# A hybrid decoder layer, projection stage: the weight load is issued one step later, the weight is prepared one step sooner

## The chip, the cores and the metric

The kernel runs on one core of a Trainium2 chip. A core has five engines with an instruction queue each: PE (TensorE, matrix products), DVE (VectorE), ACT (ScalarE), POOL (GpSimd) and SP (SyncE, which here only issues DMAs). Engines meet only through semaphores: an instruction that waits holds up everything behind it in its own queue. The metric is the device time of one execution in microseconds (us).

## The reference, cut to what matters

The program computes one layer of a decoder for a prompt of 2048 tokens and for 8 sample tokens. The stage that is changed computes the input projection of all tokens, and beside it the scores of the 8 sample queries against their past keys:

```python
xn = rmsnorm(x, p['g_pre_mix'])
proj = xn @ p['w_in']                      # (T, 1024) @ (1024, 2048)
q, k, v, u = jnp.split(proj, [ATT_WIDTH, 2 * ATT_WIDTH, 3 * ATT_WIDTH], axis=-1)
...
# samples: 8 queries, each against 64 pages of 128 keys from the paged cache
k_past = cache_k[l][page_table].reshape(bs, n_past, N_ATT_HEADS, HEAD_DIM)
z = jnp.einsum('bqhd,bkhd->bhqk', q, k_past) * (HEAD_DIM ** -0.5)
```

After it the layer does an S5 state space model, stick-breaking attention, an output mix and a gated feed-forward part. Those stages are in the program and in its time; the change does not touch them.

## The kernel before, in words

`project_all` (L122) is the first of five stages; each ends in a barrier of all engines, so what follows starts when the slowest engine of this one is done. Two streams of work run through the stage side by side.

**The weight stream.** The list `W` (L173 to L178) has NW = 40 steps, numbered n = 0 to 39. Steps 0 to 11 take one 1024x128 column block of w_in for q, k or u and multiply it with the first half of the tokens; steps 12 to 27 take two of the eight row blocks of v each; steps 28 to 39 take q, k and u again for the second half. Steps 16 to 23 also bring in the second half of x: PE transposes a tile of it at the end of a step (`turn`), ACT and DVE split it (`high`, `low`). A product in full float32 precision is made of three fast ones, so a weight is split before use. A weight passes through four hands:

- `load_w(n)`, SP, L253: DMA of 512 KB from w_in into one of WS = 3 buffers. It waits until `low_w(n - 3)` has read that buffer.
- `prepare_w(n)`, ACT, L403 and L407: scales the weight by the gain (8 instructions of 128x128 for q, k, u; 2 of 128x512 for v) and writes the rounded high part `wh`.
- `low_w(n)`, DVE, L519: writes the low part `wl`, weight minus high part, and signals `w_lo`.
- PE waits for `w_lo` of step n (L743) and multiplies (L788 for q, k, u; L763 for v). ACT copies the products out (`copy_out`, L429) and issues their stores.

**The key stream.** The samples' scores need 512 pages of keys, handled as 256 pairs k. SP loads a pair (two DMAs, L266) into one of KR = 6 buffers of `Kr`; POOL multiplies it by the query (L353), or DVE does for each fifth pair (L525); DVE adds up over the head dimension (`total`, L535) and signals `k_summed`. SP may load pair k + 6 only when `total(k)` is done: `sp.wait_ge(k_summed, k - KR + 1)` at L264, with its argument k + 6.

**How they are woven.** Every engine writes its queue in a loop over n, and takes the pairs `k_steps(n)` of step n inside it. The table `share` gives 10 or 11 pairs to each of the steps 0 to 11 and 28 to 32, 5 or 6 to the steps 12 to 15 and 24 to 27, 2 or 3 to the steps 16 to 23, 3 or 4 to the steps 33 to 38, and none to step 39. In the kernel before, SP begins step n with `load_w(n + 3)` and goes on with the loads of pairs k + 6 for the pairs k of step n. DVE does the totals of step n and then `low_w(n + 2)`. ACT copies out the products of step n and then does `prepare_w(n + 2)`.

**The tables for the next stage.** DVE also builds the tables of the state space model between steps: `widen` after step 29, `copy_lam` after step 30, `angles` after 32, `powers` and `copy_c` after 35, `tables` after 37. PE turns the raw values for them: L797 (it waits for `widen`) after its step 30, and L804 (it waits for `copy_lam`) after its step 32.

Of the kernel before, what the change touches and what calls it, by code (L numbers as in the profile page):

```python
# [84 lines left out]
WS = 3  # L85
# [36 lines left out]
def project_all(nc, ctx, A, keep, pre):  # L122
# [55 lines left out]
    NW = len(W)  # L178
# [38 lines left out]
    T_AT = {"widen": W1 + 1, "lam": W1 + 2, "angles": W1 + 4, "powers": W1 + 6, "c": W1 + 7, "rest": W1 + 9}  # L217
# [13 lines left out]
    with nc.Block() as block:  # L231

        @block.sync
        def _(sp):
            def load_x(g):
                if g >= XS:
                    sp.wait_ge(turned, g - XS + 1)
                sp.dma_start(xt[0:rows(g), g % XS, :], x_p[g - 1] if g else A["x_sample"].rearrange("b o d -> (b o) d")
                             ).then_inc(x_loaded[g % XS], 16)

            def load_w(n):
                x, i, cs = W[n]
                if n >= WS:
                    sp.wait_ge(w_lo, n - WS + 1)
                    if with_samples(n - WS):
                        used(sp, n - WS)
                if x == "v":
                    src = w_in[:, 2 * i:2 * i + 2, w_col[x]:w_col[x] + AW]
                    dst = w[:, n % WS, :].rearrange("p (k c) -> p k c", k=2)
                else:  # L250
                    src = w_in[:, :, w_col[x] + i * P:w_col[x] + (i + 1) * P]
                    dst = w[:, n % WS, :].rearrange("p (k c) -> p k c", k=KD)
                sp.dma_start(dst, src).then_inc(w_loaded[n % WS], 16)  # L253

            def load_k(k):
                if k >= NPAIR:
                    return
                b, n = k // PPS, k % PPS
                low = NPG - (n + 1) * 2
                _, ids = nc.values_load_multi_w_load_instructions(  # L260
                    table[0:1, b, low:low + 2], engines=[mybir.EngineType.SP], min_val=0, max_val=NPAGES - 1,
                    skip_runtime_bounds_check_because="DVE has put every id of the table between 0 and the last page")
                if k >= KR:
                    sp.wait_ge(k_summed, k - KR + 1)  # L264
                for j, page in enumerate(ids[::-1]):
                    sp.dma_start(Kr[:, k % KR, j, :], cache_k[bass.ds(page, 1)].rearrange("o s c -> s (o c)")).then_inc(k_loaded[k % KR], 16)  # L266

            def spread_q(b):
                if b >= 2:
                    sp.wait_ge(k_summed, (b - 1) * PPS)  # L270
                sp.dma_start(q_wide[:, b % 2, :], A["qs"][b:b + 1, :].to_broadcast([P, AW])).then_inc(q_loaded[b % 2], 16)

            def store_z(b):
                sp.wait_ge(k_summed, (b + 1) * PPS)
                sp.dma_start(A["zs"][b], zs[:, b % 2].rearrange("p h r -> p (h r)")).then_inc(z_stored[b % 2], 16)

            load_x(0)
            sp.dma_start(table_in, A["page_table"][:, :].rearrange("(o b) r -> o b r", o=1)).then_inc(table_loaded, 16)
            with nc.allow_non_contiguous_dma(reason="a gain per partition"):
                sp.dma_start(gT[:], A["g_pre_mix"].rearrange("o (k p) -> p (o k)", p=P)).then_inc(g_loaded, 16)  # L280
            sp.dma_start(wq, w_in[:, :, 0:AW]).then_inc(wq_loaded, 16)
            for g in (1, 2, 3):
                load_x(g)
            load_w(0)
            sp.wait_ge(table_ready, 1)
            for g in (4, 5, 6):
                load_x(g)
            load_w(1)
            for k in range(2):
                load_k(k)  # L290
            for g in (7, 8):
                load_x(g)
            load_w(2)
            sp.wait_ge(qs_stored, 16)
            spread_q(0)
            spread_q(1)
            for k in range(2, KR):
                load_k(k)
            for n in range(NW):
                if n + WS < NW:  # L300
                    load_w(n + WS)
                for g in prepared_in(n):
                    if 10 <= g <= 13:
                        load_x(g + 3)
                for k in k_steps(n):
                    load_k(k + KR)
                    if k % PPS == PPS - 1:
                        store_z(k // PPS)
                        if k // PPS + 2 < NS:
                            spread_q(k // PPS + 2)  # L310
                if n in (3, 4, 5, 6):
                    load_x(n + 6)
                if n == V0:
                    for j, x in enumerate(("lam_re", "lam_im")):
                        sp.dma_start(raw[:, j, :], A[x][0].rearrange("(a t) p -> a (t p)", t=2)).then_inc(params, 16)
                    sp.dma_start(ldt[:], A["log_dt"][0].rearrange("(a t) -> a t", t=2)).then_inc(params, 16)
                    for j, x in enumerate(("c_re", "c_im")):
                        for half in range(2):
                            sp.dma_start(c_raw[:, j, :, half * NP:(half + 1) * NP],
                                         A[x][0].rearrange("g c p -> (g c) p").rearrange("(j q) p -> q j p", q=P)).then_inc(bc_loaded, 16)  # L320
                    for j, x in enumerate(("b_re", "b_im")):
                        sp.dma_start(b_raw[:, j], A[x][0].rearrange("g p c -> (g p) c").rearrange("(a q) c -> q a c", q=P)).then_inc(bc_loaded, 16)
                    with nc.allow_non_contiguous_dma(reason="512 values"):
                        sp.dma_start(dT[:], A["d_skip"][0].rearrange("g c -> c g")).then_inc(bc_loaded, 16)
            for j in range(2):
                sp.wait_ge(z_stored[j], 16 * (NS // 2))
                sp.wait_ge(kt_stored[j], 16 * len(K_TURNS) // 2)
            for e in range(EV):
                sp.wait_ge(ev_stored[e], 16 * len(range(e, len(PRODUCTS), EV)))
            sp.wait_ge(s_stored, 32)  # L330
# [44 lines left out]
        def _(act):  # L375
# [89 lines left out]
                    prepare_w(g // 2 - 1)  # L465
            for n in range(NW):
                x, i, cs = W[n]
                if V0 + QT <= n < V0 + 3 * QT:
                    g = 9 + n - (V0 + QT)
                    if g == 9:  # L470
                        for d in range(4):
                            square(g + d)
                    high(g)
                    if 10 <= g <= 13:
                        square(g + 3)
                for p in FIRST_P[n]:
                    copy_out(p)
                    if n and PRODUCTS[p][1] in "qu" and PRODUCTS[p - 1][1] == "k" and PRODUCTS[p - 2][1] == "k":
                        j = K_TURNS.index(p - 1)
                        copy_keys(j - 1)  # L480
                        copy_keys(j)
                if n == V0 - 1:
                    copy_sample_rows(0, A["k_sample"][0, :, 0].rearrange("b h d -> b (h d)"))
                if n == V0 + QT:
                    copy_sample_rows(1, A["v_sample"][0, :, 0].rearrange("b h d -> b (h d)"))
                if n == T_AT["angles"] + 1:
                    act.wait_ge(ang_ready, 1)
                    act.activation(sc[:], ang[:], ACT.Sin).then_inc(sines, 1)
                if n >= 1:
                    prepare_w(n + 2)  # L490
            j = len(K_TURNS) - 1
            copy_keys(j - 1)
            copy_keys(j)
# [2 lines left out]
        def _(dve):  # L496
# [172 lines left out]
            for g in range(1, 9):  # L669
# [3 lines left out]
                if g in (4, 6, 8):  # L673
                    low_w(g // 2 - 2)
            for n in range(NW):
                steps = list(k_steps(n))
                preps = list(prepared_in(n))
                for g in preps:
# [4 lines left out]
                    total(k)  # L683
                for g in preps:
                    low(g)
                if n >= 1:
                    low_w(n + 2)
                if n == T_AT["widen"]:
                    widen()
                if n == T_AT["lam"]:  # L690
# [12 lines left out]
        def _(pe):  # L703
# [36 lines left out]
            for n in range(NW):  # L740
# [49 lines left out]
                if n and W[n - 1][0] == "k":  # L790
                    j = K_TURNS.index(FIRST_P[n - 1][0])
                    turn_keys(j)
                    turn_keys(j + 1)
                if n == T_AT["widen"] + 1:
                    pe.wait_ge(ldt_wide, 1)
                    for j in range(3):
                        last = pe.transpose(bank[:, 0, j * PAIRS:(j + 1) * PAIRS], raw[:, j, :], ident[0:PAIRS, 0:PAIRS])  # L797
                    last.then_inc(lam_turned, 1)
                if n == T_AT["lam"] + 2:
                    pe.wait_ge(bc_loaded, 16 * 7)  # L800
                    pe.wait_ge(lam_copied, 1)
                    for j in range(2):
# [1893 lines left out]
```

## Time and profile before

| | us |
|---|---|
| median of 3 executions | 3799.34 |
| lowest, highest | 3794.87, 3800.41 |
| the profiled execution, its own time | 3794.87 |
| its span | 3793.2 |
| projection stage, from start to the barrier | about 0 to 704 |
| PE, DVE, ACT, POOL busy over the whole span | 88%, 50%, 40%, 28% |

The page of the profile cuts the span into 40 slices of 94.8 us; each digit is the busy share of a slice in tenths. The projection stage is the first seven and a half:

```profile
PE   6666767667999999999779979999999999999998
DVE  5888797894332233323145545534553455345542
ACT  3222423205665666656333334423442344223332
POOL 5999698633333333333101110000000000000000
DMA  7999798714446654564444543343334333433333
```

Over the whole program PE is the busy engine. In the first 700 us it is not: POOL and the DMA engines stand near nine tenths, DVE near eight, PE near six.

### The profile page before, as it was taken

How to read it: one execution, taken by the hardware profiler on the slowest of the kernel's cores; microseconds unless marked ns; L12 is line 12 of the kernel's file. 1: busy time of each engine (PE TensorE's matmuls, PEld its weight loads, DVE VectorE, ACT ScalarE, POOL GpSimd, SP SyncE). 2: the span in 40 equal slices, each digit the busy share in tenths (PEclk: the TensorE clock that was granted, in tenths of full speed). 3: DMA queues.
4: the chain of work that ended last, by engine and by line, in shares of the span. 5: the costliest groups of instructions: out<-in, count | busy, mean ns of one | idle time of the engine just before them, and what ended most of it. 6: DMA issues, size and time to landing. Idle time of an engine off the chain costs nothing. (4 is left out here: it accounts for less than half of the span.)

```text
span 3793.2 us, 48151 instructions
## 1 busy us (share of the span) xinstructions
PE 3348.2 (88%) x14713; PEld 2293.3 (60%) x14713; DVE 1883.2 (50%) x2584; ACT 1518.0 (40%) x2479; POOL 1074.2 (28%) x929
## 2 busy tenths in 40 slices
PE   6666767667999999999779979999999999999998
PEld 4444555533444444444268857778777877777777
DVE  5888797894332233323145545534553455345542
ACT  3222423205665666656333334423442344223332
POOL 5999698633333333333101110000000000000000
PEclk8778888778999999999879989999999999999999
DMA  7999798714446654564444543343334333433333
GB/s 248 314 307 300 245 303 263 106 34 121 145 148 174 177 156 146 163 192 148 156 168 138 150 120 97 92 149 104 92 93 151 100 96 104 139 115 124 123 112 113
DMA packets 527291, 590.68 MB, mean 156 GB/s; under 512 B 82457, under 2 KB 338521, under 8 KB 526507
## 3 DMA queue, kind: packets, MB, share of 16 engines
q1 hardware_dynamic: 491704, 562.35, 49.0%
q10 hardware_dynamic: 35224, 25.46, 2.1%
q8 instruction: 96, 1.57, 0.2%
q14 instruction: 91, 0.74, 0.1%
q0 software_dynamic: 176, 0.56, 0.1%
HBM read 525.77 MB, written 61.38 MB: 155 GB/s over the span
## 5 line engine op out<-in xcount | busy, mean ns | idle before, releaser
L2322 PE MATMUL ffn_bank<-ffn_xh,ffn_wh 128*128 128x512 f32 x1408 | 557.9, 396 | 18.6 <-DVE ffn_wl L2536 18.2
L353 POOL TENSOR_TENSOR project_Kr<-project_Kr,project_q_wide 128x1024 f32<-128x1024 f32 x205 | 545.9, 2696 | 65.4 <-DMA project_Kr<-in_cache_k_dram 65.1
L2322 PE MATMUL ffn_bank<-ffn_xl,ffn_wh 128*128 128x512 f32 x1408 | 549.5, 390 | 0.0
L2322 PE MATMUL ffn_bank<-ffn_xh,ffn_wl 128*128 128x512 f32 x1408 | 548.8, 390 | 0.0
L1525 DVE SCALAR_TENSOR_TENSOR att_X<-att_X,att_bank 128x512 f32<-128x512 f32 (+2 forms) x320 | 192.9, 610 | 521.1 <-ACT att_X L1430 520.0
L1385 POOL TENSOR_TENSOR att_S<-att_S,att_X 128x512 f32<-128x512 f32 (+3 forms) x256 | 283.0, 1106 | 339.8 <-PE att_bank L1625 317.9
L2279 POOL TENSOR_TENSOR ffn_st<-ffn_st,kept_eps 128x1 f32<-128x1 f32 x16 | 4.9, 307 | 1216.1 <-ACT ffn_stage L2520 1119.9
L535 DVE TENSOR_REDUCE project_zs<-project_Kr 128x16 f32<-128x1024 f32 x256 | 303.1, 1216 | 84.9 <-POOL project_Kr L353 83.0
L2322 PEld LDWEIGHTS ffn_bank<-ffn_xh,ffn_wh 128*128 128x128 f32 x1408 | 264.9, 188 | 95.2 <-DVE ffn_wl L2536 31.0
L2322 PEld LDWEIGHTS ffn_bank<-ffn_xh,ffn_wl 128*128 128x128 f32 x1408 | 264.9, 188 | 56.4
L2322 PEld LDWEIGHTS ffn_bank<-ffn_xl,ffn_wh 128*128 128x128 f32 x1408 | 265.2, 188 | 52.4
L1620 PE MATMUL att_bank<-att_X,att_negtri 128*128 128x512 f32 (+3 forms) x640 | 289.7, 534 | 1.3 <-DVE att_X L1525 1.3
L2540 DVE TENSOR_TENSOR ffn_wdl<-ffn_wdf,ffn_wdh 128x1024 fp32r<-128x1024 f32 x88 | 107.5, 1226 | 333.5 <-ACT ffn_wdh L2446 333.5
L1428 ACT ACTIVATE att_X<-att_bank 128x512 f32<-128x512 f32 (+2 forms) x320 | 170.7, 533 | 241.9 <-PE att_bank L1609 223.9
L1625 PE MATMUL att_bank<-att_S,att_negones 128*128 128x512 f32 (+3 forms) x576 | 254.7, 524 | 0.0
L2573 DVE TENSOR_SCALAR ffn_conv<-ffn_gbuf,ffn_prm 128x512 f32<-128x512 f32 x88 | 48.1, 547 | 387.6 <-issue 203.1
L788 PE MATMUL project_bank<-project_xh,project_wh 128*128 128x512 f32 x384 | 167.2, 435 | 81.5 <-DVE project_wl L519 79.0
L2446 ACT ACTIVATE ffn_wdh<-ffn_wdf 128x1024 fp32r<-128x1024 f32 x88 | 92.8, 1059 | 344.5 <-PE ffn_bank L2424 315.2
L2536 DVE TENSOR_TENSOR ffn_wl<-ffn_stage,ffn_wh 128x1024 fp32r<-128x1024 f32 x176 | 215.1, 1222 | 30.5 <-ACT ffn_wh L2441 29.5
L2424 PE MATMUL ffn_bank<-ffn_wdh,ffn_hh 128*128 128x512 f32 x704 | 218.9, 393 | 11.6 <-DVE ffn_wdl L2540 9.5
L2424 PE MATMUL ffn_bank<-ffn_wdl,ffn_hh 128*128 128x512 f32 x704 | 218.2, 391 | 0.0
L2441 ACT ACTIVATE ffn_wh<-ffn_stage 128x1024 fp32r<-128x1024 f32 x176 | 185.8, 1056 | 80.8 <-PE ffn_bank L2322 65.0
(360 smaller groups left out, 6116.2 us busy)
## 6 DMA issues: line engine op xcount, KB each, us to landing
project_Kr<-in_cache_k_dram SPq DMA_DIRECT2D x512, 256.0 KB, 4.0
att_Vr<-in_cache_v_dram SPq DMA_DIRECT2D x512, 256.0 KB, 3.4
ffn_wdf<-in_w_down_dram SPq DMA_DIRECT2D x108, 512.0 KB, 3.4
ffn_stage<-in_w_gate_dram SPq DMA_DIRECT2D x89, 512.0 KB, 3.9
ffn_stage<-in_w_up_dram SPq DMA_DIRECT2D x88, 512.0 KB, 4.5
project_w<-in_w_in_dram SPq DMA_DIRECT2D x40, 512.0 KB, 6.0
project_xt<-in_x_prompt_dram SPq DMA_DIRECT2D x16, 512.0 KB
att_qf<-qT_dram SPq DMA_DIRECT2D x64, 128.0 KB, 3.6
```

The costliest lines, as they stand in the source:

```text
L353: pool.tensor_tensor(Kr[:, k % KR], Kr[:, k % KR], q_wide[:, b % 2, None, :].to_broadcast([P, 2, AW]), ALU.mult).then_inc(k_pool, 1)
L535: dve.tensor_reduce(zs[:, b % 2, :, 2 * n:2 * n + 2].rearrange("p h r -> p r h"), Kr[:, k % KR].rearrange("p k (h d) -> p k h d", h=H), AX ...
L788: last = pe.matmul(out, at(a, k), b[:, c % 2, k, :], start=(k == 0 and z == 0), stop=(k == KD - 1 and z == 2))
L1385: pool.tensor_tensor(new[:, r:], old[:, r:], x[:, r:], ALU.add).then_inc(s_part, 1)
L1428: act.activation(x, bank[:, s % NZ, cols(s):], ACT.Exp).then_inc(e_ready, 1)
L1525: stt(x, x, LN_TOP, z, ALU.min, ALU.max).then_inc(sp_ready, 1)
L1620: last = pe.matmul(bank[:, u % NZ, o:], negtri[:], X[:, u % NX, o:], start=False, stop=True, skip_group_check=True)
L1625: last = pe.matmul(bank[:, u % NZ, o2:], negones[:], S[:, (u - 1) % 2, o2:], start=False, stop=True, skip_group_check=True)
L2322: mm = pe.matmul(bank[:, first + f % 2, :], w[:, j, k, :], x[:, k, :], start=(k == 0 and n == 0), stop=(k == KD - 1 and n == 2))
L2424: mm = pe.matmul(bank[:, 2 * t + c, :], x[:, f, cols], w[:, sl, c * CH:(c + 1) * CH], start=(f == 0 and n == 0), stop=(f == FT - 1 and n = ...
L2441: act.activation(wh[:, j], wf[:, j], ACT.Copy).then_inc(w_hi[j], 1)
L2536: tt(wl[:, j], wf[:, j], wh[:, j].bitcast(F32), ALU.subtract).then_inc(w_lo[j], 1)
```

## The change

Five edits, all in `project_all`. In SP's queue `load_w(n + 3)` moves from the start of step n to behind its key loads. In ACT's queue `prepare_w(n + 2)` moves from the end of step n to its start. In DVE's queue `low_w(n + 2)` moves from behind the totals of step n to ahead of them. In PE's queue the two groups of transposes move up, L797 from the end of step 30 to that of 29, L804 from the end of step 32 to that of 30.

```diff
 (SP)
             for n in range(NW):
-                if n + WS < NW:
-                    load_w(n + WS)
                 for g in prepared_in(n):
...
                         if k // PPS + 2 < NS:
                             spread_q(k // PPS + 2)
+                if n + WS < NW:
+                    load_w(n + WS)
 (ACT)
             for n in range(NW):
                 x, i, cs = W[n]
+                if n >= 1:
+                    prepare_w(n + 2)
                 if V0 + QT <= n < V0 + 3 * QT:
...
-                if n >= 1:
-                    prepare_w(n + 2)
 (DVE)
             for n in range(NW):
+                if n >= 1:
+                    low_w(n + 2)
                 steps = list(k_steps(n))
...
-                if n >= 1:
-                    low_w(n + 2)
                 if n == T_AT["widen"]:
 (PE)
-                if n == T_AT["widen"] + 1:
+                if n == T_AT["widen"]:
                     pe.wait_ge(ldt_wide, 1)
...
-                if n == T_AT["lam"] + 2:
+                if n == T_AT["lam"]:
                     pe.wait_ge(bc_loaded, 16 * 7)
                     pe.wait_ge(lam_copied, 1)
```

SP's queue at the boundary of steps 0 and 1, before. `project_w` is the weight buffer, `project_Kr` the key buffers; the number at a row's start is its place in SP's queue. Row 44 is `load_w(3)`, ahead of the ten pairs of step 0, and row 95 `load_w(4)`, ahead of those of step 1:

```order
44 L253 DMA project_w<-in_w_in_dram 128x8x128 [waits project_w_lo]
45 L260 TENSOR_LOAD project_table
46 L266 ISA [waits project_k_summed]
...
91 L266 ISA [waits project_k_summed]
92 L266 DMA project_Kr<-in_cache_k_dram 128x512
93 L266 ISA
94 L266 DMA project_Kr<-in_cache_k_dram 128x512
95 L253 DMA project_w<-in_w_in_dram 128x8x128 [waits project_made,project_w_lo]
96 L260 TENSOR_LOAD project_table
97 L266 ISA [waits project_k_summed]
```

The same queue now. Row 94 is `load_w(3)`:

```order
44 L260 TENSOR_LOAD project_table
45 L266 ISA [waits project_k_summed]
46 L266 DMA project_Kr<-in_cache_k_dram 128x512
...
90 L266 ISA [waits project_k_summed]
91 L266 DMA project_Kr<-in_cache_k_dram 128x512
92 L266 ISA
93 L266 DMA project_Kr<-in_cache_k_dram 128x512
94 L253 DMA project_w<-in_w_in_dram 128x8x128 [waits project_w_lo]
95 L260 TENSOR_LOAD project_table
96 L266 ISA [waits project_k_summed]
```

The place between the key loads is the same; the weight that is loaded there is that of one step less (3 where it was 4).

DVE's queue there. `project_wl` is the low part, `project_zs` the sums. Before, with `low_w(3)` in row 35:

```order
32 L525 TENSOR_TENSOR project_Kr<-project_Kr,project_q_wide 128x1024 [waits project_k_loaded5,project_q_loaded0]
33 L535 TENSOR_REDUCE project_zs<-project_Kr 128x2x8 [waits project_k_dve]
34 L535 TENSOR_REDUCE project_zs<-project_Kr 128x2x8 [waits project_k_pool] x3
35 L519 TENSOR_TENSOR project_wl<-project_w,project_wh 128x1024 [waits project_made,project_w_hi]
36 L535 TENSOR_REDUCE project_zs<-project_Kr 128x2x8 [waits project_k_pool]
```

Now, with `low_w(3)` in row 29, between the totals of step 0 and those of step 1, and `low_w(4)` in row 37:

```order
28 L535 TENSOR_REDUCE project_zs<-project_Kr 128x2x8 [waits project_k_pool] x2
29 L519 TENSOR_TENSOR project_wl<-project_w,project_wh 128x1024 [waits project_made,project_w_hi]
30 L535 TENSOR_REDUCE project_zs<-project_Kr 128x2x8 [waits project_k_pool] x2
...
36 L535 TENSOR_REDUCE project_zs<-project_Kr 128x2x8 [waits project_k_pool] x3
37 L519 TENSOR_TENSOR project_wl<-project_w,project_wh 128x1024 [waits project_made,project_w_hi]
38 L535 TENSOR_REDUCE project_zs<-project_Kr 128x2x8 [waits project_k_pool]
```

Here too the place stays and the weight changes, the other way: at the end of a step's totals DVE now prepares the weight of one step more than before.

## Rows read from the trace of the kernel before

**Rows 1.** Busy us of each engine in two stretches, granted clock, DMA share, GB/s

```profile
76.00:327.30 251.30, 162.96 (x659) 124.03 (x657) 207.87 (x146) 57.38 (x124) 239.45 (x91) 0.80 0.94 306
619.20:704.20 85.00, 72.84 (x312) 58.16 (x313) 69.21 (x113) 28.31 (x64) 45.65 (x18) 0.94 0.59 184
```

**Rows 2.** Groups by line, 76:704 | busy us, mean ns | idle before, releaser

```profile
L353 POOL TENSOR_TENSOR project_Kr<-project_Kr,project_q_wide 128x1024 f32<-128x1024 f32 x194 | 517.0, 2698 | 60.6 <-DMA project_Kr<-in_cache_k_dram 60.3
L535 DVE TENSOR_REDUCE project_zs<-project_Kr 128x16 f32<-128x1024 f32 x244 | 289.0, 1216 | 80.4 <-POOL project_Kr L353 78.5
L788 PE MATMUL project_bank<-project_xh,project_wh 128*128 128x512 f32 x354 | 154.3, 436 | 79.0 <-DVE project_wl L519 79.0
L519 DVE TENSOR_TENSOR project_wl<-project_w,project_wh 128x1024 fp32r<-128x1024 f32 x37 | 74.7, 2019 | 23.9 <-ACT project_wh L407 23.7
```

**Rows 3.** Timeline of DVE, L519: start us, duration us; low_w(4), 13, 17, 25, 29, 34, 39

```profile
118.12 2.22 DVE L519 TENSOR_TENSOR project_wl<-project_w,project_wh 128x1024 fp32r<-128x1024 f32 x1
327.30 2.21 DVE L519 TENSOR_TENSOR project_wl<-project_w,project_wh 128x1024 fp32r<-128x1024 f32 x1
378.82 2.99 DVE L519 TENSOR_TENSOR project_wl<-project_w,project_wh 128x1024 fp32r<-128x1024 f32 x1
457.28 1.68 DVE L519 TENSOR_TENSOR project_wl<-project_w,project_wh 128x1024 fp32r<-128x1024 f32 x1 [4.13 <-ACT project_wh L407]
499.46 2.34 DVE L519 TENSOR_TENSOR project_wl<-project_w,project_wh 128x1024 fp32r<-128x1024 f32 x1
619.15 1.22 DVE L519 TENSOR_TENSOR project_wl<-project_w,project_wh 128x1024 fp32r<-128x1024 f32 x1
677.03 1.85 DVE L519 TENSOR_TENSOR project_wl<-project_w,project_wh 128x1024 fp32r<-128x1024 f32 x1 [2.60 <-ACT project_wh L407]
```

**Rows 4.** Timeline of SP's DMA issues, L253: load_w(4), 6, 28 and 36

```profile
77.67 0.39 SPq L253 DMA_DIRECT2D project_w<-in_w_in_dram  x1
119.34 0.42 SPq L253 DMA_DIRECT2D project_w<-in_w_in_dram  x1
467.33 0.42 SPq L253 DMA_DIRECT2D project_w<-in_w_in_dram  x1
621.29 0.43 SPq L253 DMA_DIRECT2D project_w<-in_w_in_dram  x1
```

**Rows 5.** Timeline of ACT: prepare_w(15)'s scaling, prepare_w(28)'s scaling and high part

```profile
334.85 1.34 ACT L403 ACTIVATE project_w<-project_w,project_gT 128x512 f32<-128x512 f32 x2 [19.74 <-DMA project_w<-in_w_in_dram]
473.65 2.45 ACT L403 ACTIVATE project_w<-project_w,project_gT 128x128 f32<-128x128 f32 x8 [10.68 <-DMA project_w<-in_w_in_dram]
476.13 1.06 ACT L407 ACTIVATE project_wh<-project_w 128x1024 fp32r<-128x1024 f32 x1
```

**Rows 6.** From issue to landing, all DMAs of L253 (first) and of L266

```profile
DMA to landing us min/median/max: 4.4/6.0/11.6
DMA to landing us min/median/max: 2.5/4.0/8.4
```

**Rows 7.** Timeline: DVE's totals in a row, its multiply without POOL's, SP's key loads

```profile
602.29 5.81 DVE L535 TENSOR_REDUCE project_zs<-project_Kr 128x16 f32<-128x1024 f32 x5
624.26 1.23 DVE L525 TENSOR_TENSOR project_Kr<-project_Kr,project_q_wide 128x1024 f32<-128x1024 f32 x1 [0.23 <-DVE pre_ang L590]
603.67 17.56 SPq L266 DMA_DIRECT2D project_Kr<-in_cache_k_dram  x20
```

**Rows 8.** Timeline of the stage's end: tables begin, last totals, SP's store of the sums

```profile
678.80 0.41 DVE L552 TENSOR_TENSOR pre_tmp<-pre_b_raw,pre_sm 128x256 f32<-128x256 f32 x1
697.27 3.47 DVE L535 TENSOR_REDUCE project_zs<-project_Kr 128x16 f32<-128x1024 f32 x3
700.77 0.35 SPq L275 DMA_DIRECT2D zs_dram<-project_zs  x1
```

**Rows 9.** Timeline of PE: the first group of moved transposes

```profile
549.88 0.50 PE L797 MATMUL project_bank<-kept_ident,pre_bb 16*128 16x16 f32 x3 [12.29 <-DVE pre_bb L564]
```

## The prediction, written before the changed kernel was run

> **What bounds the kernel now.** The page's slices say that PE is not the busy engine in the stage that changes, so I read that stage by stretches first. From 76 to 327 us POOL is busy 239.45 of 251.30 us, DVE 207.87, PE 162.96 [rows 1]. The groups of lines then say who waits for whom. POOL's multiply has 60.6 us of idle ahead of it, all for key loads. DVE's totals have 80.4 us, nearly all for POOL. PE's products have 79.0 us, all for the low part `wl`. Only 23.9 us of DVE's idle time stand ahead of L519, for ACT's high part [rows 2]. The order of limits is: POOL with its key loads, then DVE, then PE. The weight stream has slack. The end of the stage is DVE's: tables from 678.80 us, last totals at 697.27, the store of the sums at 700.77 [rows 8].
>
> Then I read the starts of L519, since each marks the end of a step's totals: `low_w(n + 2)` stands behind the totals of step n. Step 11 ends at 327.30, 15 at 378.82, 23 at 457.28, 27 at 499.46, 32 at 619.15, 37 at 677.03 [rows 3]. SP issues the first weight load of a new step shortly after: `low_w(4)` starts at 118.12 and `load_w(6)` is issued at 119.34; `low_w(34)` at 619.15, `load_w(36)` at 621.29 [rows 3, 4]. That is 1.2 and 2.1 us, 1.7 in the mean: SP passes the two key DMAs of the last pair, then reaches the weight. `load_w(4)` at 77.67 so puts the end of step 0 at about 76.0 [rows 4].
>
> **The change part by part.** The weight's path is load, prepare, low part. Before, `load_w(n + 3)` went out as DVE began step n, and DVE asked for it at the end of step n + 1: two steps of slack. Now SP issues it behind the loads of pairs k + 6 for all k of step n, so after DVE's last total of step n: one step later. ACT and DVE ask for it at the start of step n + 1: one step sooner. What is left between is nothing. At the start of each of the steps 1 to 37 DVE stands at `low_w(n + 2)` until a load that was issued a moment ago has landed and been prepared. Behind the waiting instruction in DVE's queue are all totals of the step, for those SP waits with its key loads, and for the keys POOL.
>
> The wait L, from the last total: 1.7 us until SP issues (above), 6.0 until landing (median of all 40 such loads [rows 6]), 2.45 + 1.06 for ACT's preparation of a q, k or u weight, or 1.34 + 1.06 for v [rows 5]. That is 11.2 us, or 10.1 for v. The path can be seen once before: `load_w(28)` issued at 467.33, scaling begun at 473.65 by an ACT that had waited 10.68 us for it, 6.3 us later [rows 4, 5]. Bounds for the landing: 4.4 and 11.6 [rows 6]; over 37 waits they would move the sum below by -59 and by +207. I take the median, since most went out, as they will now, just behind the keys of a pair, and the one that can be followed to a waiting ACT took 6.3.
>
> The Trainium skill (DMA: Bandwidth & Descriptors, the section on the anatomy of one DMA) puts a transfer on GpSimd's path at about 2.0 us plus its bytes over 436 GB/s. As an estimate that is 3.2 us for 512 KB, and over 37 steps it would take 104 us off the sum below; the trace disagrees, as none of its 40 loads came under 4.4 [rows 6].
>
> Now what one wait costs a step. Durations: low part 1.2 with POOL out of the way (1.22 at 619.15 [rows 3]), total 1.16 in a row, DVE's multiply 1.23 against a POOL that does not multiply, 0.88 us for SP to issue a key DMA, 1.76 for a pair [rows 7], 4.0 for keys to land [rows 6], POOL's multiply 2.7 [rows 2].
>
> *Large steps, 10 or 11 pairs.* Count from the last total of the step before. POOL has at most six pairs in its buffers, so some 11 us of work, and is done with them as DVE resumes at 11.2. DVE: low part until 12.4, totals of pairs 1 and 2 at 13.6 and 14.7, multiply and total of pair 3 at 17.1, pairs 4, 5 and 6 at 18.3, 19.5, 20.6. Each total frees a buffer. SP has issued the keys of pair 7 at 15.3, of 8 at 17.1, of 9, 10 and 11 at 18.9, 20.6, 22.4, and they land 4.0 later. POOL multiplies pair 7 from 19.3 (8 us after it ran dry), 9 from 22.9, 10 until 28.3, 11 until 31.0. The last total ends at 29.5 for 10 pairs, at 32.2 for 11: 30.8 in the mean, at which POOL again stands part way into the next pair, as at the start. Eleven such steps, 1 to 11, two of them with the shorter v wait: 337 against 327.3 - 76.0 = 251: +86. Five more, 28 to 32: 154 against 619.2 - 499.5 = 120: +34.
>
> *Steps of 5 or 6 pairs.* The keys are in their buffers and multiplied, and the sum is DVE's alone: 10.1 + 1.2 + 5.25 x 1.16 + 1.05 x 1.23 = 18.7. Steps 12 to 15: 75 against 378.8 - 327.3 = 51.5: +23. Steps 24 to 27, two with 11.2: 77 against 499.5 - 457.3 = 42: +35.
>
> *Steps of 2 or 3 pairs* (16 to 23) have a norm of x beside them, 0.75: 10.1 + 1.2 + 0.75 + 2.1 x 1.16 + 0.5 = 15.0. Eight of them: 120 against 457.3 - 378.8 = 78.5: +41. The chain transposes, `high`, `low` of the new x hangs on that norm and is over within the next wait.
>
> *The end.* Steps 33 to 37: 11.2 + 1.2 + 3.2 x 1.16 + 0.8 = 16.9, together 84.5; then tables 18.4 and the last totals 3.5 [rows 8]: 106 against 700.8 - 619.2 = 81.6: +25. `angles` and `powers` now stand between the last total and the wait, and run inside it.
>
> Sum: 86 + 34 + 23 + 35 + 41 + 25 = **244 us**.
>
> *What I cost at nothing.* ACT stands at its scaling with the copies of step n behind it. PE's steps n and n + 1 need only banks that ACT emptied in step n - 1, so PE's work goes on beside DVE's step; it is some 12 us a step (72.84 us for the last six [rows 1]) and up to twice that at the lower of the two clock levels (granted 0.80 of full in the mean now), against steps of 15 to 31. The moved transposes: PE waited 12.29 us for `widen` after step 30 [rows 9]; it will wait longer after 29, and then for `copy_lam` after 30. What is left to it is nine steps, 109 us, while DVE still has 2 x 30.8 + 106 = 168 us. Were DVE as fast as before, it would have 2 x 24 + 82 = 130, so even then this edit costs nothing. The gain that the change can bring, DVE's 23.9 us ahead of L519, is in the sum, since I replaced whole steps.
>
> The profiled execution took 3794.87 us; with 244 more it is 4039. It was the fastest of the three; from the median 3799.34 the sum gives 4043. I take **4042**.
>
> **The rivals.**
> *The key stream hides the wait in the large steps.* POOL has work for about 11 us when DVE stops, just as long as the wait. If keys land and DVE catches up so fast that POOL never dries, only the small steps pay: 23 + 35 + 41 + 25 = 124, so 3923. For it: POOL's six buffers. Against it: the seventh pair's load cannot go out until DVE has resumed, and needs 1.76 + 4.0 us; in the kernel before POOL already lost 60.3 us to key loads [rows 2].
> *The wait is longer.* If landings and SP's passage take 3 us more a step (the rows go up to 11.6 [rows 6]), 37 x 3 = 111 more: 4153. For it: the load goes out right behind 512 KB of keys. Against it: DVE's stop empties the DMA queues, which were 0.94 busy [rows 1].
> *Faster.* Weights ready a step sooner, with DVE never waiting at L519: the 23.9 us go [rows 2], 3775. It decides if a load lands 3.5 us before the last total of its step, so is issued 9.5 us before it. SP's queue has it behind the key load that this very total releases. Only for pairs from 250 on, which have no load k + 6, is SP free of the total, and no weight load stands there.
> *No effect*, because SP, ACT and DVE end up in the same overlap as before: 3799. The queue orders speak against it.
>
> **How the numbers follow.** Forecast 0.80 (own range 3985 to 4100: landings between 4.5 and 7.5 us, 37 x -1.5 to 37 x +1.5), hidden in large steps 0.08, longer wait 0.08, faster 0.02, no effect 0.02. The range 3975 to 4105 leaves out most of the two outer cases and the edges of the forecast, near 2 in 10. A measurement of this kernel tells 0.2% (8 us) from no change. Faster 0.02, within it 0.02, slower 0.96.
>
> **What would show each step.** Right: L519 waits for L407 about 37 times, 8 to 12 us each, some 380 us in all; SP's issue of L253 comes 1 to 3 us after a last total, and L519 some 11 us after that total; steps of 30 us from 76 us on and the stage's end near 948 us; POOL's idle time for key loads grows to well over 150 us; all later stages are as long as before. The first rival shows large steps of 23 us, the second landings of 9 us. The prediction is wrong if L519 does not wait, or if PE's wait for ACT's copies becomes the long one, which would mean that the banks, and not DVE, set the step.

## The result, and the profile after

| | before | changed |
|---|---|---|
| median us | 3797.2 (4 runs) | 4041.65 (4 runs) |
| lowest, highest | 3794.87, 3800.41 | 4036.6, 4046.07 |
| span of the profiled execution | 3793.2 | 4039.1 |
| projection stage until its barrier | 704.2 | 949.3 |

The ratio is 1.0643, 95% interval 1.0625 to 1.0661. Of the 245.9 us by which the span grew, 245.1 are in the projection stage; the rest of the program takes 3089.0 us before and 3089.8 now.

The same five lines of the page of the changed kernel, and the granted clock (tenths of full; one slice is 101 us, so the stage is now the first nine and a half):

```profile
PE   6445355556689999999996997999999999999998
DVE  5555444557933333223324454553454255435543
ACT  3111231121156666666642333442343244323332
POOL 5667434755433333333320110000000000000000
PEclk8677677776889999999997998999999999999999
DMA  7677545756155555655454454334334333433433
```

POOL and the DMA engines fell from about nine tenths to between four and seven, DVE from eight to five. No engine is near full: the stage is a chain of waits. For the steps 1 to 11, and for the end from 832.2 us on, this is the view by stretches that answers [rows 1], with its columns (busy us of PE, PE's weight loads, DVE, ACT and POOL, then granted clock, DMA share, GB/s):

```profile
67.70:401.40 333.70, 170.08 (x715) 132.05 (x714) 182.78 (x150) 54.29 (x122) 223.63 (x94) 0.73 0.73 237
832.20:949.30 117.10, 64.35 (x264) 51.35 (x264) 68.67 (x112) 30.46 (x67) 43.08 (x18) 0.75 0.45 141
```

The groups by line from 76 to 949 us, which answer [rows 2]:

```profile
L353 POOL TENSOR_TENSOR project_Kr<-project_Kr,project_q_wide 128x1024 f32<-128x1024 f32 x193 | 463.7, 2427 | 309.1 <-DMA project_Kr<-in_cache_k_dram 308.5
L535 DVE TENSOR_REDUCE project_zs<-project_Kr 128x16 f32<-128x1024 f32 x246 | 288.7, 1215 | 52.1 <-POOL project_Kr L353 50.4
L519 DVE TENSOR_TENSOR project_wl<-project_w,project_wh 128x1024 fp32r<-128x1024 f32 x37 | 50.2, 1356 | 367.2 <-ACT project_wh L407 357.2 <-PE project_bank L788 10.0
L403 ACT ACTIVATE project_w<-project_w,project_gT 128x128 f32<-128x128 f32 x164 | 50.2, 388 | 402.5 <-DMA project_w<-in_w_in_dram 402.5
```

DVE's idle time ahead of the low part went from 23.9 us to 367.2, and POOL's for key loads from 60.3 to 308.5. The 10.0 us that the view puts down to PE is one wait, and ACT's high part ends just before that wait does, as the next rows show.

The boundary between two large steps (n = 2 ends, n = 3 begins) can be read from engine to engine: DVE, SP, ACT, DVE, then POOL (start us, duration us):

```profile
126.65 1.22 DVE L535 TENSOR_REDUCE project_zs<-project_Kr 128x16 f32<-128x1024 f32 x1 [1.09 <-POOL project_Kr L353]
...
128.98 0.39 SPq L253 DMA_DIRECT2D project_w<-in_w_in_dram  x1
...
134.25 2.45 ACT L403 ACTIVATE project_w<-project_w,project_gT 128x128 f32<-128x128 f32 x8 [20.72 <-DMA project_w<-in_w_in_dram]
136.74 1.06 ACT L407 ACTIVATE project_wh<-project_w 128x1024 fp32r<-128x1024 f32 x1
...
137.84 1.65 DVE L519 TENSOR_TENSOR project_wl<-project_w,project_wh 128x1024 fp32r<-128x1024 f32 x1 [9.97 <-PE project_bank L788]
...
148.37 18.63 POOL L353 TENSOR_TENSOR project_Kr<-project_Kr,project_q_wide 128x1024 f32<-128x1024 f32 x8 [9.97 <-DMA project_Kr<-in_cache_k_dram]
```

The last total ends at 127.87. The load is issued 1.1 us later, ACT begins 5.3 us after that, needs 3.5 us, and DVE goes on at 137.84: a wait of 10.0 us. The totals of step 3 stand behind the waiting instruction in DVE's queue and cannot run. POOL ran dry at 138.4 and got its next keys at 148.4.

### The profile page after: what moved, and what is told of

Its sections match the earlier page's. It is cut to its first block and busy times, and to the rows that moved or that the text cites. A ratio compares the mean times of both kernels' runs of the same rounds, so it can differ in the third digit from the quotient of the medians.

```text
span 4039.1 us, 48151 instructions
## 1 busy us (share of the span) xinstructions
PE 3353.1 (83%) x14713; PEld 2300.7 (57%) x14713; DVE 1817.5 (45%) x2584; ACT 1515.4 (38%) x2479; POOL 1021.7 (25%) x929
## 5 line engine op out<-in xcount | busy, mean ns | idle before, releaser
L353 POOL TENSOR_TENSOR project_Kr<-project_Kr,project_q_wide 128x1024 f32<-128x1024 f32 x205 | 494.9, 2439 | 313.9 <-DMA project_Kr<-in_cache_k_dram 313.3
L2322 PEld LDWEIGHTS ffn_bank<-ffn_xh,ffn_wh 128*128 128x128 f32 x1408 | 264.7, 188 | 95.6 <-DVE ffn_wl L2536 30.9
L403 ACT ACTIVATE project_w<-project_w,project_gT 128x128 f32<-128x128 f32 (+1 forms) x224 | 80.1, 435 | 614.5 <-DMA project_w<-in_w_in_dram 613.8
L2536 DVE TENSOR_TENSOR ffn_wl<-ffn_stage,ffn_wh 128x1024 fp32r<-128x1024 f32 x176 | 215.1, 1222 | 30.5 <-ACT ffn_wh L2441 29.5
L519 DVE TENSOR_TENSOR project_wl<-project_w,project_wh 128x1024 fp32r<-128x1024 f32 x40 | 55.3, 1383 | 367.2 <-ACT project_wh L407 357.2
L2424 PE MATMUL ffn_bank<-ffn_wdh,ffn_hl 128*128 128x512 f32 x704 | 218.2, 391 | 0.0
```

The source lines that it names most:

```text
L353: pool.tensor_tensor(Kr[:, k % KR], Kr[:, k % KR], q_wide[:, b % 2, None, :].to_broadcast([P, 2, AW]), ALU.mult).then_inc(k_pool, 1)
L2322: mm = pe.matmul(bank[:, first + f % 2, :], w[:, j, k, :], x[:, k, :], start=(k == 0 and n == 0), stop=(k == KD - 1 and n == 2))
L2424: mm = pe.matmul(bank[:, 2 * t + c, :], x[:, f, cols], w[:, sl, c * CH:(c + 1) * CH], start=(f == 0 and n == 0), stop=(f == FT - 1 and n = ...
L2536: tt(wl[:, j], wf[:, j], wh[:, j].bitcast(F32), ALU.subtract).then_inc(w_lo[j], 1)
```

## The experiments

Where a table below gives stretches, I counted the 256 totals of DVE one by one in each trace and took the end of the last one of each step. "Wait" is the time from there to the start of the next low part.

**Half of the change: only the load later.**

```diff
 (SP)
             for n in range(NW):
-                if n + WS < NW:
-                    load_w(n + WS)
...
+                if n + WS < NW:
+                    load_w(n + WS)
```

> Only the weight load is moved (behind the key loads of its step); preparation and low part stay where they were. Theory A (a wait of about 11 us from the last total, less the slack that is left): one step of slack is left, 23 us in the large steps and 10 to 13 in the small ones, so nothing in the large steps and 0 to 2 us in the steps 12 to 27: 3797 to 3825, I say 3807. Theory B (the load's place behind 512 KB of keys in the DMA queue is itself what costs): most of the 244 us stay, 3950 or more.

Measured: 3797.91 us, ratio 0.9997 (0.9984 to 1.001). Theory B falls: the load's place behind the keys costs nothing by itself.

**The other half: only preparation and low part sooner.**

```diff
 (ACT)
+                if n >= 1:
+                    prepare_w(n + 2)
...
-                if n >= 1:
-                    prepare_w(n + 2)
 (DVE)
+                if n >= 1:
+                    low_w(n + 2)
...
-                if n >= 1:
-                    low_w(n + 2)
```

> Only preparation and low part are moved (one step sooner); the load stays ahead of the key loads. Theory A: again one step of slack is left, so the large steps lose nothing and the small ones 0 to 3 us: 3790 to 3825, I say 3805. Theory C (it is the order in ACT's queue, copies of the products behind the preparation, that holds PE and so the stage): most of the 244 us stay here, 3950 or more.

Measured: 3801.3 us, ratio 1.001 (0.9998 to 1.0021). Theory C falls too. Neither half costs anything that can be told from nothing; together they cost 244 us. In the one profiled execution of each, the stage ended at 710.2 us with the load later and at 712.5 with the preparation sooner, where it was 704.2. So a few us of the small waits that I had allowed for may be there: the intervals of the whole time reach from -6 to +8 us, and one execution each cannot tell.

**The changed kernel, the load ahead of the last two, or the last five, key pairs of its step.**

```diff
 (SP, in the changed kernel; 5 in place of 2 in the second)
+                ks = list(k_steps(n))
+                at = ks[-2] if len(ks) >= 2 else (ks[0] if ks else None)
+                if at is None and n + WS < NW:
+                    load_w(n + WS)
-                for k in k_steps(n):
+                for k in ks:
+                    if k == at and n + WS < NW:
+                        load_w(n + WS)
                     load_k(k + KR)
...
-                if n + WS < NW:
-                    load_w(n + WS)
```

> The changed kernel, but with the weight load ahead of the last two key pairs of its step instead of behind them. Theory A: the load goes out two totals sooner, 4.6 us where POOL sets the pace (the sixteen large steps) and some 3 us in the small ones, and the wait and the step shrink by as much: 16 x 4.6 + 21 x 3 = 137 us less than the changed kernel, about 3905. Theory B (DMA order or bandwidth): two pairs make no difference, 4020 to 4040.

> The same with the load ahead of the last five pairs. Theory A: in large steps it goes out 11.5 us sooner and the wait is gone (steps of 23 to 24 us again); in steps of 5 or 6 pairs the load is then at the start or second place of the step and 2 to 4 us of wait are left in each; in those of 2 or 3 pairs 7 us. 16 x 1 + 13 x 3 + 8 x 4 = 87 at most above the kernel before: 3815 to 3885, I say 3850.

Measured: 3935.09 us with two pairs, ratio 1.0365 (1.0335 to 1.0395), and 3796.6 us with five, ratio 0.9995 (0.9981 to 1.001). The direction is theory A's, both sizes were off. With two pairs the wait fell from 10.8 to 7.4 us in the sixteen large steps, 3.4 and not 4.6, and a large step from 30.5 to 27.9: 107 us came back instead of 137. The low part's group of the two-pair kernel:

```profile
L523 DVE TENSOR_TENSOR project_wl<-project_w,project_wh 128x1024 fp32r<-128x1024 f32 x37 | 68.7, 1856 | 231.2 <-ACT project_wh L411 231.1
```

136 us of wait less, 107 us of time less. With five pairs I had expected up to 87 us of rest, and the time shows none. The small steps then have their load at the step's start or within a pair of it, and the step that lies between issue and use covered most of the weight's way: from the last total to the low part, the steps 12 to 27 waited 2.6 us in the mean instead of 10.4. DVE's idle time ahead of the low part was 55.5 us in all (23.9 before), and the stage ended at 708.5 in the profiled execution, 4.3 us later than before, which the interval of the whole time does not exclude.

**The changed kernel, PE's transposes left where they were.**

```diff
 (PE, in the changed kernel)
-                if n == T_AT["widen"]:
+                if n == T_AT["widen"] + 1:
...
-                if n == T_AT["lam"]:
+                if n == T_AT["lam"] + 2:
```

> The load late and the preparation early, as in the changed kernel, but PE's two groups of transposes left where they were. Theory A: all 244 us come from the pair, and the transposes only lengthen waits that PE has anyway: 4035 to 4045. Rival D (PE's waits of 47 and 14 us for these tables put PE behind, and PE ends the stage 2.4 us after DVE's last work): 4030 or less, by as much as PE's end is earlier.

Measured: 4040.61 us, ratio 1.0637 (1.0619 to 1.0655), the changed kernel's own. The fifth of the edits costs nothing, though PE waits long for it in the changed kernel, as its timeline shows:

```profile
742.59 0.49 PE L797 MATMUL project_bank<-kept_ident,pre_bb 16*128 16x16 f32 x3 [47.00 <-DVE pre_bb L564]
...
770.39 1.94 PE L804 MATMUL project_bank<-kept_ident,pre_tmp 128*128 128x128 f32 x8 [13.90 <-DVE pre_lam L569]
```

Before, the first of these waits was 12.29 us [rows 9]. PE's barrier came at the same time with and without the edit (949.4 and 949.3), so rival D falls.

**The changed kernel with seven key buffers.**

```diff
-KR = 6
+KR = 7
...
-    junk = m.sb("junk", [P, D])
+    junk = tmp[:, 1, 0:D]
```

> The changed kernel with seven key buffers instead of six (the discarded output of the squares goes to the tables' scratch, to make room). Theory A, with POOL running dry in the large steps: POOL has one pair more to work on while DVE waits, 2.2 us, so each of the sixteen large steps is 2.2 us shorter and the small ones, which are DVE's, stay: 35 us less than the changed kernel, 4006. If the large steps were bound by DVE alone there would be no difference: 4040.

Measured: 4030.89 us, ratio 1.0611 (1.0593 to 1.0629). Some 11 us came back, not 35. DVE's totals and low part:

```profile
L535 DVE TENSOR_REDUCE project_zs<-project_Kr 128x16 f32<-128x1024 f32 x251 | 291.4, 1214 | 14.4 <-POOL project_Kr L353 12.6
...
L519 DVE TENSOR_TENSOR project_wl<-project_w,project_wh 128x1024 fp32r<-128x1024 f32 x37 | 54.1, 1462 | 389.4 <-ACT project_wh L407 388.6 <-DVE pre_sm L629 0.8
```

DVE's wait for POOL is nearly gone (50.4 to 12.6 us), so the seventh buffer did what it should. But the wait for the low part grew: in the large steps from 10.8 to 12.0 us, and 1.0 us of those 1.2 lies between the last total and the load's issue (1.4 to 2.5). DVE adds up pairs faster than SP issues key loads (1.16 against 1.76 us a pair [rows 7]). That would explain it: with POOL out of the way, DVE's last total finds SP still behind, and the weight load stands behind all of that. No run separates this reading from others. The chain has more than one link of the same length.

**The changed kernel with four raw weight buffers**, the queues as in the change, but the load behind step n's keys is that of weight n + 4.

```diff
+WB = 4
-    w = m.sb("w", [P, WS, KD * P])
+    w = m.sb("w", [P, WB, KD * P])
...
             load_w(2)
+            load_w(3)
...
-                if n + WS < NW:
-                    load_w(n + WS)
+                if n + WB < NW:
+                    load_w(n + WB)
```

(All uses of the raw weight `w` take buffer n % WB; `wh` and `wl` keep n % WS. The discarded output of the squares is moved as above to make room.)

> The changed kernel with four buffers for the raw weight instead of three (high and low parts keep three), and the load of weight n + 4 behind the keys of step n. The places in all four queues are those of the changed kernel, but a load has one step again before DVE asks for it. Theory A: the 244 us are gone, 3795 to 3815, I say 3802. Theory C' (what costs is the order of the queues, ACT's copies and DVE's totals behind the weight work): 3950 or more.

Measured: 3798.29 us, ratio 0.9999 (0.9989 to 1.0009). All 244 us are gone with every queue in the changed order. The low part's group:

```profile
L521 DVE TENSOR_TENSOR project_wl<-project_w,project_wh 128x1024 fp32r<-128x1024 f32 x37 | 72.0, 1945 | 28.1 <-ACT project_wh L409 27.8 <-DVE pre_ang L592 0.2
```

**A try for a faster kernel: the load late alone, and a quarter of the pairs multiplied by DVE.**

```diff
-    on_dve = lambda k: k % 5 == 2
+    on_dve = lambda k: k % 4 == 2
```

> Only the weight load late (as in the first experiment), and each fourth pair multiplied by DVE instead of each fifth. POOL sets the pace of the large steps; its share falls from 0.80 to 0.75 of the pairs, 0.05 x 2.7 x 10.5 = 1.4 us a step, 16 x 1.4 = 22 us less: 3776. Rival: the DMA queues, busy 0.94 in those steps, do not give more keys, or DVE is too full: 3790 to 3800.

Measured: 3807.07 us, ratio 1.0018 (1.0008 to 1.0027), a little slower. POOL had fewer multiplies but waited more for keys (74.0 us against 60.3 [rows 2]):

```profile
L353 POOL TENSOR_TENSOR project_Kr<-project_Kr,project_q_wide 128x1024 f32<-128x1024 f32 x182 | 496.2, 2756 | 74.4 <-DMA project_Kr<-in_cache_k_dram 74.0
```

The rival that the keys do not come faster fits, with the DMA share at 0.95 from 76 to 327 us; whether the DMA engines or the ring of six buffers hold them was not tried. No version that I ran beats the kernel before by more than its interval.

**The wait made shorter without touching a queue's order: the scaling left out.**

```diff
 (ACT, in the changed kernel)
-                for k in range(per_tile(n)):
-                    act.activation(v[:, k, :], v[:, k, :], ACT.Copy, scale=...).then_inc(w_scaled, 1)
-                act.wait_ge(w_scaled, SCALED[n])
+                if n < WS:
+                    ... (the same three lines)
```

> The changed kernel with the scaling by the gain left out of the preparation from weight 3 on, so that a part of the wait goes away without any other queue being touched: 2.45 us for 22 weights of q, k, u and 1.34 for 15 of v (one execution's rows), 74 us in all. Theory A in full (a us of wait is a us of step): 3968. Theory A with what the earlier runs showed of the large steps (3.5 us less wait gave 2.5 us less step): some 60 us less than the changed kernel, 3982. If the wait were not what sets the step: 4040.

Its products lack the gain from weight 3 on. Measured: 3979.15 us, ratio 1.0479 (1.0461 to 1.0496), 62 us less than the changed kernel, where 60 to 74 were expected. DVE's idle time ahead of the low part went from 367.2 to 298.9, 68 us: 0.9 us of time for a us of wait.

**The same with a quarter of each weight loaded.**

```diff
 (SP, in the changed kernel, from weight 3 on; q, k and u)
-                sp.dma_start(dst, src).then_inc(w_loaded[n % WS], 16)
+                sp.dma_start(dst[:, 0:2, :], src[:, 0:2, :]).then_inc(w_loaded[n % WS], 16)
...
```

(For v it is 256 columns of one row block. The rest of each buffer keeps older values, so the products differ.)

> The changed kernel with only a quarter of each weight loaded from weight 3 on (128 KB in place of 512; the rest of the buffer keeps older values, so the products differ). Landing would fall from 5.7 us to 3 or so, as key loads of 256 KB took 3.8 in the median: 2.7 us less in each of 37 waits, 100 us, of which 0.75 to 1 reaches the step: 3942 to 3967, I say 3955. If the landing time were mostly the queue of keys ahead of the load, it would hardly fall: 4020.

Measured: 3991.9 us, ratio 1.0514 (1.0496 to 1.0531), 50 us less and not 87. DVE's idle time ahead of the low part was 301.8 us, 65 less, so here 0.76 us of time for a us of wait. The load's size matters less than I thought. Weight loads from 60 us on, KB each and median us to landing, in the changed kernel and then in this one:

```profile
project_w<-in_w_in_dram SPq DMA_DIRECT2D x37, 512.0 KB, 5.6
```

```profile
project_w<-in_w_in_dram SPq DMA_DIRECT2D x37, 128.0 KB, 4.1
```

A quarter of the bytes took 1.5 us less. As an estimate, the line through these two points has 3.6 us at no bytes, so most of the landing would not be the weight's own transfer. What it is, the wait behind key loads or a fixed cost, was not tried. The Trainium skill (DMA: Bandwidth & Descriptors, the section on the anatomy of one DMA) puts that fixed part, on GpSimd's path, at about 2.0 us; on SP's queue and amid key loads the estimate from these runs is 3.6 us.

## Why the prediction came out as it did

The median was forecast at 4042 us and measured at 4041.65. The mechanism was right: two steps of slack, of which each half of the change takes one, and the runs with one half alone, with a fourth buffer and with a shorter wait bear it out. The closeness is partly luck: terms were off by 11 us one way and 10 the other, and one claim, that PE's work goes on beside DVE's, did not hold.

| | forecast | measured | lengths before, now |
|---|---|---|---|
| start, until step 0 ends | 0 | -1 | 68.6, 67.7 |
| steps 1 to 11 | +86 | +75 | 258.8, 333.7 |
| steps 12 to 15 | +23 | +25 | 51.5, 76.5 |
| steps 16 to 23 | +41 | +51 | 73.1, 124.2 |
| steps 24 to 27 | +35 | +30 | 47.5, 77.1 |
| steps 28 to 32 | +34 | +35 | 119.7, 154.4 |
| steps 33 to 38, tables | +25 | +28 | 81.5, 109.8 |
| last total to the next stage | 0 | +2 | 3.5, 6.0 |
| sum | +244 | +245 | |

**The wait.** Forecast 11.2 us for q, k, u and 10.1 for v from the last total; measured 10.8 in the mean of the large steps and 10.4 in the steps 12 to 27. Its links in the large steps: 1.4 to the issue (forecast 1.7), 8.3 until the high part begins (forecast 6.0 + 2.45), and that part's 1.06.

**The large steps.** The recurrence gave 30.8 us a step, and the trace has 30.3 and 30.9. That POOL runs dry was right (9.97 us at the step shown, forecast 8). But the recurrence made POOL the only limit, and the runs with seven buffers and with two pairs show that DVE and SP stand close behind it: a us less wait brings about 0.75 us in these steps, and a seventh buffer 0.6 us a step instead of 2.2.

**Steps 1 to 11 before: the step that failed in the reading.** I put the end of step 0 at 76.0 from the issue of `load_w(4)` at 77.67 [rows 4]. The totals themselves say otherwise. Timeline of DVE in the kernel before; the tenth total of the program, the last of step 0, is the second row:

```profile
65.06 1.22 DVE L535 TENSOR_REDUCE project_zs<-project_Kr 128x16 f32<-128x1024 f32 x1 [1.02 <-POOL project_Kr L353]
67.40 1.22 DVE L535 TENSOR_REDUCE project_zs<-project_Kr 128x16 f32<-128x1024 f32 x1 [1.11 <-POOL project_Kr L353]
```

Step 0 ended at 68.6. The load came 9 us later because it has a second wait, for `made`, which was plain in the queue's order at that place: the samples use the raw weight of step 1, and PE had not finished with it. SP's waits from 60 to 100 us, in the kernel before (us in total, times, longest):

```profile
SPq L199 <- PE project_bank L788: 7.7, 1, 7.7
```

So SP held its key loads there, and step 1 before was 28 us long. With the load behind the keys it was 23.6 (in the first experiment). The term was too large by 7.4 us for this, and by some 3 more for the step length (337 forecast for eleven steps, 333.7 measured).

**Steps 16 to 27.** I cut the time before at the start of the low part of step 23, at 457.28, though its row says that DVE had sat idle for 4.13 us ahead of it [rows 3]; the last total ended at 452.0. This moved some 5 us from one term into the other. The eight smallest steps took 15.5 us each where I had 15.0.

**What was costed at nothing.** The PE transposes: right, by a run. PE beside DVE without a wait for ACT's banks: wrong. PE's waits from 68 to 950 us in the changed kernel, the largest for ACT and the largest for the low part:

```profile
PE project_bank L737 <- ACT project_ktok L438: 133.7, 8, 26.8
PE project_bank L785 <- ACT project_ev L429: 52.7, 3, 19.7
PE project_bank L754 <- DVE project_wl L519: 20.6, 2, 10.5
```

With three smaller groups (42.1, 29.4 and 15.5 us) PE waited 273 us for ACT's copies, and 46 us for the low part; before, the two were 19 and 142. The prediction named just this as a sign of being wrong, since the banks would then set the step. The sign came and its meaning did not. Each of the 37 waits that ACT has ahead of its scaling ends with a weight load, none with PE, and the kernel with four buffers has ACT's queue in the same order and PE waiting for the copies of the keys up to 19.5 us at a time, at the time of the kernel before. PE was late, but nothing that sets DVE's step waited for it, until the end of the stage. That end in the changed kernel, from DVE, SP, PE and ACT:

```profile
939.92 3.47 DVE L535 TENSOR_REDUCE project_zs<-project_Kr 128x16 f32<-128x1024 f32 x3
943.42 0.35 SPq L275 DMA_DIRECT2D zs_dram<-project_zs  x1
```

```profile
944.20 0.63 PE L737 MATMUL project_bank<-kept_ident,project_ev 128*128 128x128 f32 x4 [1.41 <-ACT project_ktok L438]
```

```profile
945.49 0.39 ACTq L440 DMA_DIRECT2D out_k_prompt_dram<-project_ktok  x1
```

I had nine steps of PE, 109 us, beside 168 us of DVE. But ACT's copies now stand behind a preparation that waits for a load, and PE waits for ACT's copies of the keys before it may turn the next ones. PE is held back to DVE's pace, does its last two steps after the last low part, and the store of the last keys is issued 2.1 us after DVE's last work. The barrier is 6.0 us behind the last total where it was 3.5.

**The rivals.** That the key stream hides the wait in large steps: no, they are 30 us long. That the wait is longer: no, the median landing was 5.7 us where it had been 6.0. Faster, and no effect: no.

## What to carry to other kernels

A prefetch distance is a number of steps between issue and use, and moving the issue later and the use sooner each takes one: count both ends of a chain over all queues before calling a move free. Here a distance of two steps and one of one step run equally fast to within 0.2%, and none costs the whole latency, 10 to 11 us, at each of 37 steps. Where an engine's total releases the next load of another stream, put no load that is needed at once behind it: two pairs earlier gave back 107 us, five gave back everything. To find where a step ends, take the last instruction of its own work, not the first of the next one, which can have waits of its own.

## What the runs showed of the hardware that I had not expected

Two kinds of instructions got shorter while DVE and POOL overlapped less. Before and now, in mean ns: POOL's multiply 2698 and 2427, the low part on DVE 2019 and 1356 [rows 2], with the same sizes; DVE's totals kept theirs, 1216 and 1215. Over 193 multiplies that is 52 us less of POOL's time. How much of it reached the stage is not shown: POOL waited 308.5 us for keys, but the large steps were forecast with 2.7 us a multiply.

PE's granted clock in the steps 1 to 11 went from 0.80 to 0.73, with PE idle for half of the time instead of a third. PE was not on the path, so nothing can be read off this for the time.
